# A hybrid DeltaNet and convolution layer: weight quarters requested behind their last use, and new orders for every engine

## The edit

Only constants change. `WEIGHTS`, the distance in schedule time between the last matmul of a quarter and its next request, goes from 14.34 to 0.1. The other constants shift the place of nearly every instruction in the order of its engine: `SOLVE` (the 16x16 solves on GpSimd) from 33.97 to 24.21, its step `SUB` from 0.3 to 0.59, the trips through DRAM (`X_OUT`, `X_IN`, `UV_OUT`, `UV_IN`), the inversion's products (`INV`), and the step of the output tiles (`OUT_T`) from 5.5 to 6.16. No operation, buffer or transfer is added or taken away. Every wait is, as before, an instruction of its own.

```diff
--- before.py
+++ after.py
@@ -22,32 +22,32 @@
 
 
 T = 21.92
-PROJ = {"k": -0.64, "q": 2.12, "v": 7.6}
-CONV = {"k": 6.55, "q": 6.57, "v": 16.89}
-Z_AT = 12.91
-BLOCK = (2.96, 10.32, 14.51, 18.73)
-STEP, TAP = 0.34, 0.37
-TURN_K, GRAM, TURN_V = 10.1, 11.22, 29.84
-WINDOW, DECAY = 26.44, 21.19
-SUB = 0.3
-SOLVE, BACK, DECAYED, SPREAD = 33.97, 25.19, 48.26, 46.68
-WEIGHTS = 14.34
-INV = {"Q": 47.37, "QT": 48.06, "Q2": 52.77, "QU": 53.38, "Q2T": 56.45, "Q2W": 59.19, "Q4T": 59.47, "Q4W": 61.26}
-KEYS_AT, SCAN, TILE = 64.03, 66.06, 5.5
-NORM_AT, ROOT_AT, OUT_AT = 86.91, 88.84, 92.25
-C_COPY, C_MUL, C_TAPS, C_GATE, C_SILU, C_MIX = 4.94, 5.97, 7.22, 6.29, 2.48, 18.43
-Q_SQUARE, O_SQUARE, O_GATE = 11.41, -7.22, 6.85
-P_COPY, C_SILU_K, C_SILU_Q, C_SILU_V, Z_SILU = 0.11, 0.38, -40.45, 2.36, 0.42
-K_SCALE, G_DIAG, G_NORM, G_MASK, G_MASK2, V_SCALE = 4.59, -8.03, 1.94, -28.9, -11.23, 2.29
-W_ROW, X_OUT, X_IN, X_OFF, UV_OUT, UV_IN, ROWS = -10.96, 17.46, 20.91, 20.54, 16.92, -6.63, 19.18
-I_COPY, I_SUM, WK_COPY = 1.1, 1.01, 0.95
-IJ, GJ = 0.17, 0.2
-Y_AT, KY_AT, QS_AT, S_AT, WV_AT = 0.19, 2.25, 2.52, 3.96, -0.54
-TAIL, ZERO, U_SPLIT = 10.36, -8.48, -5.77
-STORE = -0.63
+PROJ = {"k": -1.16, "q": 1.24, "v": 6.84}
+CONV = {"k": 6.47, "q": 6.83, "v": 17.01}
+Z_AT = 13.04
+BLOCK = (2.15, 10.48, 14.98, 18.01)
+STEP, TAP = 0.25, 0.27
+TURN_K, GRAM, TURN_V = 10.07, 10.92, 29.64
+WINDOW, DECAY = 25.76, 23.39
+SUB = 0.59
+SOLVE, BACK, DECAYED, SPREAD = 24.21, 24.18, 46.84, 41.46
+WEIGHTS = 0.1
+INV = {"Q": 45.43, "QT": 46.9, "Q2": 52.31, "QU": 52.99, "Q2T": 55.44, "Q2W": 58.37, "Q4T": 59.63, "Q4W": 61.49}
+KEYS_AT, SCAN, TILE = 64.1, 65.85, 5.47
+NORM_AT, ROOT_AT, OUT_AT = 87.72, 89.92, 93.78
+C_COPY, C_MUL, C_TAPS, C_GATE, C_SILU, C_MIX = 5.61, 7.86, 5.71, 5.85, 3.74, 18.93
+Q_SQUARE, O_SQUARE, O_GATE = 15.77, -3.63, -0.11
+P_COPY, C_SILU_K, C_SILU_Q, C_SILU_V, Z_SILU = 0.78, 2.08, 1.04, 0.16, -0.46
+K_SCALE, G_DIAG, G_NORM, G_MASK, G_MASK2, V_SCALE = 2.28, -7.34, -14.26, -21.95, -14.37, -0.09
+W_ROW, X_OUT, X_IN, X_OFF, UV_OUT, UV_IN, ROWS = 0.71, 12.52, 21.56, 15.0, 13.94, -8.56, -0.94
+I_COPY, I_SUM, WK_COPY = 1.86, 0.87, -0.74
+IJ, GJ = 0.21, 0.01
+Y_AT, KY_AT, QS_AT, S_AT, WV_AT = 1.27, 2.3, 2.66, 2.64, -0.98
+TAIL, ZERO, U_SPLIT = 4.49, 2.49, -0.16
+STORE = 0.54
 
 OUT = NU * T + 14.0
-OUT_T = 5.5
+OUT_T = 6.16
 
 
 def play(*streams):
```

## The computation

```python
def hybrid_layer(x, ...):                     # x: (8, 2048, 1024) float32
    proj = rmsnorm(x, norm_in_w) @ w_in       # 1024 -> 8208 columns
    qkv, z_g, b_g, a_g, gate_b, gate_c, h_c, z_c = split(proj)
    # 8 heads x 128: gated DeltaNet
    q, k, v = split(silu(causal_depthwise_conv(qkv, conv_qkv_w)))   # 4 taps
    q, k = l2norm(q) * 128 ** -0.5, l2norm(k)
    beta, g = sigmoid(b_g), -exp(A_log) * softplus(a_g + dt_bias)
    o = gated_delta_rule_chunked(q, k, v, g, beta)  # triangular solve in a chunk, state across
    o = rmsnorm(o, gdn_norm_w) * silu(z_g)
    # 1024 channels: short gated convolution, 3 taps
    y_c = gate_b * (causal_depthwise_conv(gate_c * h_c, conv_w) + conv_b) * silu(z_c)
    return x + concatenate([o, y_c]) @ w_out

def reference(x, ..., final_norm_w):
    return rmsnorm(hybrid_layer(x, ...), final_norm_w)
```

## Where the time went without the edit

| | before |
|---|---|
| median of 3 runs | 1005.25 us |
| the profiled execution: time | 1009.17 us |
| its slowest core's span | 1007.6 us |
| spans of its 8 cores | 971.6 to 1007.6 us |
| PE / VectorE / ScalarE / GpSimd busy | 89% / 60% / 56% / 51% |
| mean granted clock of the slowest and the fastest core | 0.975 and 0.990 |
| s_wh and s_wc, from issue to landing (median) | 6.7 and 7.8 us |

### One profiled run, no edit

The page is one execution under the profiler, slowest core; times in us unless marked ns, Lnnn a source line. Parts: engine busy times, 40 slices in busy tenths (PEclk is TensorE's granted clock), DMA queues, the critical chain, the costliest instruction groups (busy, mean ns, idle before and its releaser), DMA issues.

```text
span 1007.6 us, 22965 instructions; the slowest of 8 cores (971.6 to 1007.6 us)
## 1 busy us (share of the span) xinstructions
PE 901.8 (89%) x5445; PEld 625.2 (62%) x5445; DVE 607.9 (60%) x1478; ACT 564.1 (56%) x1088; POOL 512.6 (51%) x1370
## 2 busy tenths in 40 slices
PE   0259998999899979998999899989999999499997
PEld 0145566777667757776777577757776777365443
DVE  1464665767676747665677567657767777144443
ACT  3456555666566656665666566656666666234321
POOL 2201668666665665658556665666567655300000
PEclk9999999999999989999999899999999999599999
DMA  9721117212622272126112811281236122845683
GB/s 202 191 66 37 43 40 117 44 40 46 111 44 40 41 115 45 39 41 120 40 39 50 152 41 40 48 154 41 43 59 112 40 44 48 203 155 187 198 259 118
DMA packets 114400, 88.01 MB, mean 87 GB/s; under 512 B 73280, under 2 KB 90464, under 8 KB 114272
## 3 DMA queue, kind: packets, MB, share of 16 engines
q1 hardware_dynamic: 101904, 65.53, 25.6%
q0 software_dynamic: 12368, 21.01, 13.4%
HBM read 80.19 MB, written 27.33 MB: 107 GB/s over the span
## 4 chain that ended last, share of the span: by engine, by line
PE 67%; DMA 14%; issue 6%; DVE 6%; POOL 5%; ACT 2%; SPq 1%; DVEq 0%; POOLq 0%; ACTq 0%
PE p_pb L843 16%; PE p_pb L679 14%; PE p_pb L857 11%; PE p_pb L692 7%; PE p_pb L755 7%; DMA s_UVc<-scr_uv 4%; PE p_pb L707 3%; DMA s_xt<-x 3%; DMA s_wc<-wsg 3%; DMA scr_uv<-s_UVb 2%; POOL s_tw L577 2%; POOL s_UVb L580 2%; PE p_pb L743 1%; ACT s_junk L871 1%; DMA s_Xb<-scr_x 1%
## 5 line engine op out<-in xcount | busy, mean ns | idle before, releaser
L843 PE MATMUL p_pb<-s_hT,s_wc 128*128 128x512 bf16 x1024 | 356.1, 392 | 6.0 <-DMA s_wc<-wsg 6.0
L679 PE MATMUL p_pb<-s_hT,s_wh 128*128 128x512 bf16 x768 | 248.7, 395 | 7.4 <-DMA s_wh<-wsg 7.4
L577 POOL TENSOR_TENSOR s_tw<-s_Xb,s_UVb 32x15 f32<-32x15 f32 (+7 forms) x480 | 148.9, 310 | 141.6 <-DMA s_Xb<-scr_x 81.6
L580 POOL TENSOR_TENSOR s_UVb<-s_UVb,s_tw 32x15 f32<-32x15 f32 (+7 forms) x480 | 154.7, 322 | 70.0 <-POOL s_tw L577 2.1
L843 PEld LDWEIGHTS p_pb<-s_hT,s_wc 128*128 128x128 bf16 x1024 | 92.2, 98 | 69.7 <-issue 19.6
L1217 DVE SCALAR_TENSOR_TENSOR s_S<-s_S,s_egl,p_pb 128x128 fp32r<-128x128 f32 x128 | 43.8, 342 | 134.6 <-PE p_pb L810 134.2
L857 PE MATMUL p_pb<-s_wo,s_ml 128*128 128x512 bf16 x512 | 120.2, 385 | 2.9 <-DMA s_ml<-scr_mix 2.9
L679 PEld LDWEIGHTS p_pb<-s_hT,s_wh 128*128 128x128 bf16 x768 | 71.0, 99 | 77.0 <-issue 31.6
L707 PE MATMUL p_pb<-s_hT,s_wh 128*128 128x512 bf16 x256 | 88.3, 386 | 0.0
L1010 ACT ACTIVATE s_yv<-p_pb,s_pk 128x128 fp32r<-128x128 f32 x128 | 47.9, 374 | 61.0 <-PE p_pb L805 57.4
L857 PEld LDWEIGHTS p_pb<-s_wo,s_ml 128*128 128x128 bf16 x512 | 46.7, 99 | 56.0 <-issue 5.7
(11 more groups left out here) (157 smaller groups left out, 2357.8 us busy)
## 6 DMA issues: line engine op xcount, KB each, us to landing
s_xt<-x SPq DMA_DIRECT2D x16, 512.0 KB, 12.4
s_wh<-wsg POOLq DMA_DIRECT2D x32, 256.0 KB, 6.7
s_wc<-wsg POOLq DMA_DIRECT2D x32, 256.0 KB, 7.8
s_Grow<-scr_g SPq DMA_DIRECT2D x32, 256.0 KB, 3.9
scr_x<-s_Xf SPq DMA_DIRECT2D x32, 256.0 KB, 2.5
s_xr<-x SPq DMA_DIRECT2D x16, 512.0 KB, 4.3
s_ml<-scr_mix SPq DMA_DIRECT2D x16, 512.0 KB, 5.0
y<-s_yt SPq DMA_DIRECT2D x16, 512.0 KB, 3.3
```

The source lines that it names most:

```text
L577: own.up(pool.tensor_tensor(out=tw[:, 0:i, i:16], in0=x[:, 0:i, i:i + 1].to_broadcast([32, i, 16 - i]), in1=u[:, i:i + 1, i:16].to_broadca ...
L580: own.up(pool.tensor_tensor(out=u[:, 0:i, i:16], in0=u[:, 0:i, i:16], in1=tw[:, 0:i, i:16], op=ALU.subtract))
L679: i = pe.matmul(bank(key)[:, :], lhsT=wh[:, "qkv".index(s), c, :], rhs=hT[:, c, blk(tb)], start=(c == 0), stop=(c == 7))
L843: i = pe.matmul(bank(key)[:, :], lhsT=wc[:, col, ch, :], rhs=hT[:, ch, blk(tb)], start=(ch == 0), stop=(ch == 7))
```

## On the chip

Slower: a run takes 3.1% more time than it did.

The changed kernel takes 1038.22 us (median of 4 runs, 1032.11 to 1039.58) against 1005.59 us beside it: a ratio of 1.0311, 95% interval 1.0276 to 1.0346. It is 33 us slower. In its profiled execution (1032.11 us) the spans of the 8 cores are 1014.2 to 1030.5 us, all of them longer than the longest of before (1007.6 us). Some executions of a kernel fall into a second, slower state with a lower clock; the times given are medians of all runs, while ratios and intervals are of the fast runs alone.

A forecast was written before the change was run, and what follows sets the result against it. The prediction took the PE to bound the kernel, leaving its waits and lost clock to win. Gains of 13 + 7 + 2 + 3 = 25 us, against 3 us for new waits, gave 983 us, range 967 to 1000.

The forecast's parts named there:

- the PE bounds the kernel in the steady stretch: From 80 to 850 us, PE busy about 96% on the slowest core and about 98% on the fastest.
- 13 us from the weights: PE waits of 7.4 us for s_wh and 6.0 us for s_wc, nearly all to go with requests 14 us earlier.
- 7 us from the earlier solve: Steady stretch: block solve some 10 us earlier against the projections; of 10.5 us waiting for s_UV, 6 to 8 us go.
- 2 us near the end: Near the end, a 9.8 us wait from a 14 us trip of s_UVc beside the last output weights; 2 us gained.
- 3 us from the clock: Slowest core's granted clock, 0.97 to 0.98 in several stretches: fewer waits should give back a few microseconds, say 3.
- 3 us for new waits: Set against the gains: 3 us, since every engine runs strictly in its written order and all orders change.
- The strongest way to the other side: GpSimd waits before the solve, quarters' traffic delays Xb and UVc trips, ScalarE and VectorE late: 1014 us; chance of slower 0.08.

## Looking back

### Why the prediction was wrong

The forecast was 983 us (967 to 1000), a gain of 22 us; measured were 1038.2 us against 1005.6 us, a loss of 33 us.

**The main cause.** The new orders put one GpSimd product of 1.3 us, the convolution group's last (`s_mc`), directly beside VectorE's taps, instead of inside the block solve. With that product alone moved back inside the solve, and the orders of the PE, VectorE and ScalarE left as the change made them, the kernel took 1013.5 us: 25 of the 33 us. The product does its harm in two ways. First, VectorE's first tap, a TENSOR_SCALAR, takes 1382 ns in the median in place of 547 ns beside it (548 ns with the product moved back), and the inversion's last sum behind the taps comes late: the PE's waits for that sum (`s_W`) rise from 4.4 to 22.1 us between 80 and 850 us, and are 2.5 us with the product moved back. Second, the product itself is late at a change of head: it holds `s_szc` (the silu of the group's gate), this holds a PSUM bank, and the PE waits 12.9 us for it; at five changes of head the product and the one ahead of it also hold a copy of two columns for 3.05 us, and the scan's state behind it comes late (4.2 us of waits).

The place of the product needs the other new orders to hurt so much: moved out of the solve in the kernel before, it cost some 4 us only, though it lengthened VectorE's busy time by 28.6 us. A likely reason, argued and not varied by itself, is the slack ahead of the last sum. In the old orders one further tap stood ahead of it, and in 23 of 32 units VectorE was idle there (median 0.42 us) until the PE had its product ready; in the new orders both stand ahead, and in 2 of 32.

**That the PE bounds the kernel in the steady stretch** was right: its waits there rise from 30.4 to 48.7 us, and 28 intervals hold 21.9 of the 22.9 us between the slowest cores' spans. (The fastest core's busy share from 80 to 850 us was 97%, and not 98% as the prediction read it; nothing hangs on it.)

**13 us from the weights** was right for the waits: 13.4 us of them before, none after. What was missed is the price: GpSimd, which runs in its written order, is held 30.1 us over the seven changes of head until the PE has read a quarter, and the solve waits behind it. With the product back inside the solve, requests at a distance of 5.0 in place of 0.1 took the hold away, kept the PE's waits for weights at zero, and brought 1013.5 down to 1000.0 us. With the distance put back to 14.34 and the product left where the change put it, the kernel took 1050.3 us, as 37 us of waits for weights came in: a head's first quarter was then requested behind the solve and not within it, 3.4 to 3.5 us before the PE was ready for it in place of 7.0 to 10.2 us.

**7 us from the earlier solve** was near in its number: the waits for its result went from 10.5 to 5.0 us. But part of that is luck, as the PE was late for other reasons: with the product moved back the same waits are 19.5 us, and only with the requests at 5.0 as well are they 5.1 us. **2 us near the end** did not come: a wait of 9.8 us for `s_UV` fell to 2.7 us, but that for the first mixes rose from 2.9 to 10.3 us. **3 us from the clock** did not come either: the mean granted clock of the slowest core was 0.975 before and is 0.977 now, and that of the core with the highest went from 0.990 to 0.983.

**3 us for new waits** is the step that failed. It was a lump, put down because every order changed, and the measured waits for `s_W`, `s_szc` and `s_S` come to 34 us more than before on the slowest core (22.1 + 12.9 + 4.2 less 4.4 and 0.5). What the lump left out is the cause told above: GpSimd's product beside VectorE's taps, with which 25 of the 33 us went when it was moved. The constants held the warning: the last sum stands at 62.4 in schedule time and the convolution product with all its taps at 62.2, just ahead, and `s_Xoff` and `s_mc` both at 15.0 of a unit, while VectorE works from SBUF.

**The strongest way to the other side** (GpSimd held by the requests, and their traffic on the short trips, 1014 us) named a real part, the hold. The traffic did no harm: the trip of `s_UVc` took 2.2 us in the median (2.1 us before) and 6.3 us at the longest (13.9 us before). It did not name the collision of GpSimd and VectorE.

What stays open: how much the hold before the requests costs by itself in the changed kernel, since requests at a distance of 5.0 were run only with the product moved back; and how the 25 us divide between the hold of the taps and the chain from the late product over `s_szc` to a PSUM bank. The 12.9 us of waits at the end of that chain lie in the first interval, where another wait took their place when they went.

### What to carry to other kernels

When a change lays out the orders of several engines anew, compare which instructions of GpSimd and VectorE now run at the same time: look for a VectorE instruction whose mean or median has grown though its shape has not, and then for what stands behind it. Ask for what is needed early, but not so early that the asking engine must stand still for the buffer; the queue in which the request stands has other work behind it. What a delay on an engine that is 60% busy costs depends on the order behind it: the same product beside the same engine was worth 4 us in one order and 25 us in the other, with 29 and 42 us of additional busy time on VectorE.

### What the runs showed of the hardware

Three kinds of VectorE instruction whose tensors all lie in SBUF were held while GpSimd formed a 128x512 product, and the profile counts the hold as their own duration: TENSOR_SCALAR 547 to 1382 ns, SCALAR_TENSOR_TENSOR with two inputs in SBUF 0.75 to 1.58 us, a COPY of 128x2 from 0.16 to 3.05 us behind two such products. Beside the same products, VectorE instructions with one input in PSUM kept their times (L1244 0.69 us, L1205 0.68 us). So VectorE's busy time went from 641.7 to 599.5 us when one GpSimd instruction was moved. The hold works the other way too: in the kernel before with the product moved, `s_mc` started 0.07 us after a TENSOR_SCALAR of 0.54 us and took 1.60 in place of 1.28 us. The Trainium skill, "SBUF — State Buffer", section "Who interferes with whom", says that VectorE and GpSimd share one pair of SBUF ports, that an instruction that needs it holds it to its end while the other engine's blocks fully, and that a VectorE instruction with at most one SBUF input outside the two-port modes is not touched. The trace agrees, by the numbers above. TENSOR_SCALAR and COPY, which have one such input here, are among those that the section names as able to run in a two-port mode; no run here shows the mode itself.
